# 128 instead of 96 tokens through row gathers in a mixture-of-experts layer, 416 instead of 448 columns through the dense product

### Which function is being tuned?

```python
qb = einsum('td,dc->tc', x, w_query)               # 8 routing heads, two halves of 128 each
s1, s2 = qb . keys1, qb . keys2                    # 128 scores per half
v1, i1 = top_k(s1, 16); v2, i2 = top_k(s2, 16)
best, pos = top_k(v1[:, None] + v2[None, :], 16)   # 16 of 256 pairs
idx  = (i1 * 128 + i2)[pos]                        # experts: 16384 = 128 * 128
gate = softmax(best)
act  = gelu(einsum('thkd,td->thk', expert_u[idx], x))
out  = einsum('thk,thkd->td', gate * act, expert_v[idx])
```

### What does the change do?

NG becomes 128 and ND 416, and there are 13 groups of 32 tokens instead of 14. Since 13 is odd, the buffers that the down stage lays over the two group buffers change places, and with them which of the two SP waits for first.

```diff
-NG = 96
+NG = 128
 ND = NTOK - NG
...
-GROUPS = 14
+GROUPS = 13
...
-        PA = [put(f"pa{n}", [P, ND], F32, E0 + n * ND * 4) for n in range(4)]
-        PG = [put(f"pg{n}", [P, GROUPS, GSET * GTOK], F32, (E0 + NKEY * GTOK * 4, spare)[n]) for n in range(2)]
-        P_hi = [put(f"p_hi{n}", [P, ND], F32R, E0 + (4 + n) * ND * 4) for n in range(4)]
+        first, last = GROUPS % 2, (GROUPS - 1) % 2
+        pa_at = E0 + first * NKEY * GTOK * 4
+        PA = [put(f"pa{n}", [P, ND], F32, pa_at + n * ND * 4) for n in range(4)]
+        PG = [put(f"pg{n}", [P, GROUPS, GSET * GTOK], F32, (E0 + last * NKEY * GTOK * 4, spare)[n]) for n in range(2)]
+        P_hi = [put(f"p_hi{n}", [P, ND], F32R, pa_at + (4 + n) * ND * 4) for n in range(4)]
...
-            sp.wait_ge(g_stored[0], 16 * (GROUPS // 2))
+            sp.wait_ge(g_stored[first], 16 * (GROUPS // 2))
             for c in range(4):
                 load_a(c)
                 load_late(T_VV + c)
                 if c == 0:
-                    sp.wait_ge(g_stored[1], 16 * (GROUPS // 2))
+                    sp.wait_ge(g_stored[last], 16 * ((GROUPS + 1) // 2))
                     load_g(0)
```

### Where does the old version spend its time?

How to read it: one execution, slowest core, us unless ns; L and a number is a source line. 1 busy time by engine, 2 the same in 40 slices (tenths; PEclk the granted TensorE clock), 3 DMA queues, 4 the chain that set the end, 5 groups by cost and what they waited for, 6 DMA issues and landing times.

```text
span 2326.4 us, 36028 instructions
## 1 busy us (share of the span) xinstructions
PE 2266.4 (97%) x13664; PEld 2117.7 (91%) x13664; DVE 1395.2 (60%) x2470; ACT 880.3 (38%) x1455; POOL 768.4 (33%) x436
## 2 busy tenths in 40 slices
PE   6999999999999899999999999999999999999997
PEld 5997699999999899999999999999899999999996
DVE  5115722343323278999787778776666666666664
ACT  4112312222232233433466666765333333333332
POOL 3430022244434233576654445444311111111110
PEclk8999989999999999999999999999999999999998
DMA  3220035422223312466699999998998889898981
GB/s 130 92 82 5 14 128 169 156 97 88 86 73 121 109 64 73 141 196 183 182 293 302 293 294 294 296 297 279 333 287 249 283 250 280 254 275 248 277 255 55
DMA packets 165118, 441.07 MB, mean 190 GB/s; under 512 B 16888, under 2 KB 80376, under 8 KB 162936
## 3 DMA queue, kind: packets, MB, share of 16 engines
q1 hardware_dynamic: 115288, 278.81, 37.3%
q0 software_dynamic: 28672, 100.68, 15.5%
q10 hardware_dynamic: 21024, 59.78, 7.0%
HBM read 368.70 MB, written 70.50 MB: 189 GB/s over the span
## 4 chain that ended last, share of the span: by engine, by line
PE 94%; DVE 3%; DMA 1%; ACT 1%; issue 1%; POOL 0%; ACTq 0%; DVEq 0%; SPq 0%; POOLq 0%
PE pair L537 29%; PE pair L827 27%; PE pair L806 25%; PE pair L785 4%; PE pair L716 1%; PE pair L708 1%; PE pair L558 1%; PE pair L754 1%; PE pair L636 1%; PE pair L617 1%; DMA w_raw<-in_wtiles 1%; PE pair L657 1%; DVE ht L1161 0%; DVE rs L1146 0%; DVE h_lo L1155 0%
## 5 line engine op out<-in xcount | busy, mean ns | idle before, releaser
L496 POOL TENSOR_TENSOR w_lo<-w_raw,w_hi 128x1024 fp32r<-128x1024 f32 x160 | 404.0, 2528 | 729.7 <-ACT w_hi L858 729.6
L1561 DVE TENSOR_TENSOR w_lo<-w_raw,w_hi 128x1024 fp32r<-128x1024 f32 x208 | 254.7, 1225 | 281.0 <-ACT w_hi L1127 189.3
L806 PE MATMUL pair<-h_hi,w_hi 128*128 128x448 f32 x1024 | 381.2, 372 | 0.0
L827 PE MATMUL pair<-p_hi,w_hi 128*128 128x448 f32 x1024 | 375.5, 367 | 4.8 <-DVE p_lo L1603 4.8
L806 PE MATMUL pair<-h_hi,w_lo 128*128 128x448 f32 x1024 | 375.8, 367 | 0.0
L827 PE MATMUL pair<-p_lo,w_hi 128*128 128x448 f32 x1024 | 375.4, 367 | 0.0
L827 PE MATMUL pair<-p_hi,w_lo 128*128 128x448 f32 x1024 | 375.4, 367 | 0.0
L806 PE MATMUL pair<-h_lo,w_hi 128*128 128x448 f32 x1024 | 374.3, 366 | 0.0
L858 ACT ACTIVATE w_hi<-w_raw 128x1024 fp32r<-128x1024 f32 x243 | 256.1, 1056 | 229.9 <-PE pair L537 174.9
L537 PE MATMUL pair<-h_hi,w_hi 128*128 128x272 f32 x1536 | 328.6, 295 | 13.0 <-DVE h_lo L1155 8.0
L508 POOL DMA_INDIRECT erow<-in_vrows,row_idx x128 | 147.6, 1153 | 572.1 <-DVE y_tok L1588 552.1
(11 more groups left out here) (280 smaller groups left out, 3124.7 us busy)
## 6 DMA issues: line engine op xcount, KB each, us to landing
w_raw<-in_wtiles SPq DMA_DIRECT2D x368, 512.0 KB
pg<-g_scratch SPq DMA_DIRECT2D x17, 1792.0 KB, 11.9
a_scratch<-a_ring ACTq DMA_DIRECT2D x128, 224.0 KB
g_scratch<-g_st ACTq DMA_DIRECT2D x14, 2048.0 KB, 8.1
pa<-a_scratch SPq DMA_DIRECT2D x128, 224.0 KB, 2.7
c_ring<-in_c0T SPq DMA_DIRECT2D x32, 256.0 KB, 2.7
o_cs<-cn_ring SPq DMA_DIRECT2D x32, 256.0 KB, 2.0
x_in<-in_x SPq DMA_DIRECT2D x8, 272.0 KB, 4.7
```

Of the source, the lines that this page charges most:

```text
L496: nc.gpsimd.tensor_tensor(w_lo[r % RING][:, :, :], w_raw[r % RING][:, :, :], w_hi[r % RING][:, :, :].bitcast(F32), ALU.subtract).then_inc( ...
L806: mm = nc.tensor.matmul(out[:, 0:ND], w[r][:, k, :], flat(x_part)[:, k, 0:ND], start=(k == 0 and w is w_hi and x_part is H_hi), stop=(k == ...
L827: mm = nc.tensor.matmul(bank(d)[:, 0:ND], w[r][:, d, :], x_part[s][:, :], start=(c == 0 and w is w_hi and x_part is P_hi), stop=(c == CHUN ...
L1561: nc.vector.tensor_tensor(w_lo[r][:, :, :], w_raw[r][:, :, :], w_hi[r][:, :, :].bitcast(F32), ALU.subtract).then_inc(lo2_made, 1)
```

### What were the times without the change?

| | before |
|---|---|
| median of three runs | 2328.93 us (2326.87 to 2333.86) |
| the profiled execution's own time | 2328.1 us |
| its span, first to last instruction | 2326.4 us |
| PE / PEld busy | 2266.4 / 2117.7 us |
| VectorE / ScalarE / GpSimd busy | 1395.2 / 880.3 / 768.4 us |
| DMA | 441.07 MB |

### Faster or slower?

Change in run time: -4.1%.

The changed kernel takes 2233.89 us (median of four, 2229.41 to 2236.1) against 2327.97 us before: a ratio of 0.9588, 95% interval 0.9565 to 0.9612. The profiled execution took 2229.41 us, its span is 2227.7 us. The forecast was wrong in size: 94 us were gained and 44 forecast.

A forecast was written before the change was run, and what follows sets the result against it. TensorE bounds the kernel, DMA engines close behind. Terms of -15.5 (tiles 0 to 47), +4.2 (twelve groups), -4 (last tiles), -29 (chunks) and 0 (tail) gave -44 us: 2328.1 to 2284 us, range 2234 to 2335.

The forecast's parts named there:

- TensorE's gain: Up and down stage matmuls: 32 fewer columns save 13.4 ns each, 82.5 us over 256 tiles; one group fewer saves 7.1 us.
- the forecast's bound of -41: Down stage, 128 chunks: the most that could be gained, at TensorE's pace of 36.7 us per eight chunks.
- VectorE, ScalarE, GpSimd at nothing: Row operations, routing and gather issue cost no time; TensorE would wait 0.5 us more before the first pair.
- 25.6 us of slack: Routing beside tiles 0 to 46: VectorE's waits, 15.7 us for exponentials and 9.9 for the last turn, cover TensorE's 15.1 us lead.
- The bytes: DMA traffic after the change: 10.37 MB per five up tiles, 346 GB/s at TensorE's pace; 10.87 MB per eight chunks, 296 GB/s.
- the ceiling: DMA engines can move at most 325 GB/s in the up stage and 290 in the down stage.
- its check: Gathers in groups: two more rows per engine cost up to 0.47 us, making 33.1 us at most of DMA work against 29.94.
- the last tiles (340): Tiles 108 to 127: 38.4 MB at 340 GB/s take 113 us, -4 us, bounds -18 and +11.
- the two DMA terms of +4 and -4 us: Up stage: twelve groups at 325 GB/s give +4.2 us, tiles 108 to 127 at 340 GB/s give -4 us.
- The down stage's -29: 128 chunks: at 290 GB/s eight take 37.5 us instead of 39.3, gaining 29 us.
- the whole gain: Rival: DMA engines rise to 346 GB/s in the groups when asked, -94 us, 2234 us; chance 0.17.
- the one against it: Argument against the rival of 2234 us: a group of the same mix moved 324 GB/s at a DMA share of 0.99.

The follow-up runs named there:

- Experiment 3: Each up tile's result stored two or three times: kernel before 2331.37 and 2351.05 us, changed kernel 2247.73 and 2279.54 us.
- Experiment 1: Kernel before, with each gather fetching 128 rows instead of 96, the added rows unused: 2325.95 us against 2329.03, ratio 0.999.

### Why was the prediction wrong?

- **TensorE's gain** (82.5 us by columns, 7.1 us for the group): right in kind and a little small. The up stage gave 14.1 ns per matmul (203.3 to 189.2), the down stage 15.9 (628.48 and 579.63 us over 3072), where the forecast had 13.4 for both. That is 8 us more in the down stage, which is why it went below the forecast's bound of -41.
- **VectorE, ScalarE, GpSimd at nothing:** right in the number. VectorE does 25.4 us of 29.87 in a group; TensorE's wait for the first one-hots is 2.7 us, against 1.4 and a forecast of 0.5 more. In the routing it was close: of 25.6 us of slack 15.1 were to be used, and 22.4 of the waits named there went (the last turn's from 9.9 to 3.2 us, all of those for exponentials). The chain now runs through VectorE there, and 32 columns further on the slack is missing.
- **The bytes:** right within 2%: 10.37 MB per group forecast at 346 GB/s, 352 seen over ten groups.
- **What failed is the ceiling.** The step was "I take 325 GB/s in the up stage", with 290 in the down stage, read from stretches at a share of about 1, and its check, two rows more per engine and gather at up to 0.235 us each. Both halves were wrong. Experiment 3 shows that a share near 1 with TensorE at full pace bounds the rate from below: even with 96-row gathers 332 GB/s left that pace untouched and the engines went on to 360 GB/s. Experiment 1 shows that the price of the added rows was not 0.47 us but 0.14 us per engine and gather, and that loads and stores paid nearly all of it back. An average price per row (0.235 us) was put on marginal rows. The down stage says the same: with 128-row gathers in the kernel before the same stretch of it went from 267 to 289 GB/s while the share fell from 0.88 to 0.85, and the changed kernel moved 302 GB/s over 450 us at 0.89, with TensorE full, over the 290 that was set as the most.

```profile
1690.00:2200.00 510.00, 510.00 (x2502) 469.56 (x2501) 338.25 (x395) 170.43 (x208) 85.45 (x82) 1.00 0.88 267
```
```profile
1690.00:2200.00 510.00, 510.00 (x2502) 469.56 (x2501) 339.04 (x396) 170.79 (x209) 88.34 (x83) 1.00 0.85 289
```
```profile
1650.00:2100.00 450.00, 450.00 (x2388) 445.85 (x2387) 318.86 (x380) 160.84 (x200) 83.20 (x79) 1.00 0.89 302
```

- **A misread row.** "The trace has no stretch of a group's length above 324" does not hold: the last two of the earlier trace rows together are 39 us at 337 GB/s. The forecast used them for the last tiles (340) and not for the groups.
- **The sum:** the two DMA terms of +4 and -4 us were -18.5 (over eleven groups) and -16.7; against the forecast that is 35 of the 55 us that it fell short of the span's -99. The down stage's -29 against -49 is the other 20, 12 by its ceiling of 290 GB/s and 8 by the pitch.
- **Rivals:** the whole gain, at 0.17 and 2234 us, is what happened. The sentence for it was nearer, in that added rows cost less than the average one (that they follow back to back was not looked at), than the one against it (324 at 0.99 in a group of the same mix): TensorE was not held in that stretch, so 324 was what was asked for and not what could be had.
- The Trainium skill, DMA: Bandwidth & Descriptors, section Specifications, was nearer than the forecast's ceiling. Its 435 GB/s for the fabric was not reached in any stretch shown (the most is 408 over 20 us), and its 358 per core for HBM did not bind, as 381 were moved at TensorE's full pace with one core at work.

### What carries over to other kernels?

Read a DMA share near 1 as a lower bound of what the engines can move as long as the engine on the path doesn't wait; to bound it better, add traffic nobody needs until a period grows, and then read in the chain whether the rate or the landing of the added transfers made it grow. Price added work at the margin and by its shape: here the rows 97 to 128 of a gather cost a seventh of a microsecond where the average said half of one, so it is worth a run to see whether an operation that leaves partitions idle can be enlarged almost for free. When a path speeds up, count the slack of every chain that must keep up with it by a run that goes one step further. And when a period stops shrinking below a rate that was reached elsewhere, look at how long one transfer takes to land against the depth of its ring.

### What did the runs show of the hardware that was not expected?

- A row of 4 KB took 0.181 us of one engine's time in a gather of 128 rows, 0.224 in one of 96 and 0.245 us in one of 64, and the shape of the gathers changed the price of other transfers: at 336 GB/s the same weight loads took 26.4% of the engines beside 96-row gathers and 23.1% beside 128-row ones.
- Mixed loads, stores and gathers of one core reached 389 GB/s over 384 us, at a share of 1.01.
- A DMA share of 0.98 to 0.99 stood at 313, 332 and 381 GB/s, with TensorE at full pace in all three.
